# Order of x's loads, of two z tiles' SiLU, and of the first norm's work on ScalarE and VectorE

**Profiler page.** One profiled execution on the slowest core, in us unless ns is written; L12 is line 12 of the kernel. 1 busy time (PEld: TensorE's weight loads), 2 busy tenths in 40 slices (PEclk: granted clock), 3 DMA queues, 4 the chain that ended last, 5 costly groups with the idle time before them and its releaser, 6 DMA issues.

```text
span 1222.3 us, 16210 instructions
## 1 busy us (share of the span) xinstructions
PE 1206.3 (99%) x5941; PEld 1005.5 (82%) x5941; DVE 849.1 (69%) x1570; ACT 643.3 (53%) x1196; POOL 87.0 (7%) x78
## 2 busy tenths in 40 slices
PE   7999999999999999999999999999999999999998
PEld 6998887888878887888788888888888888888887
DVE  4526898899889988999783633334788888884321
ACT  6615788678776879687866532223423323232210
POOL 1000001400051002400120000000000000000000
PEclk9999999999999999999999999999999999999999
DMA  8512243235412542244319333343233333334240
GB/s 244 164 30 74 70 104 87 52 89 102 112 44 70 112 102 64 52 104 104 104 36 306 124 104 104 104 139 120 68 104 90 100 102 89 104 96 135 98 138 35
DMA packets 230148, 124.65 MB, mean 102 GB/s; under 512 B 85197, under 2 KB 209717, under 8 KB 230069
## 3 DMA queue, kind: packets, MB, share of 16 engines
q1 hardware_dynamic: 228167, 120.40, 35.2%
q10 hardware_dynamic: 1902, 3.21, 0.7%
HBM read 110.99 MB, written 12.58 MB: 101 GB/s over the span
## 4 chain that ended last, share of the span: by engine, by line
PE 91%; DVE 4%; ACT 3%; DMA 1%; issue 1%; SPq 0%; ACTq 0%; DVEq 0%
PE g L681 16%; PE g L683 16%; PE g L682 16%; PE g L744 4%; PE g L746 4%; PE g L745 4%; PE t L674 4%; PE s L881 3%; PE ob L897 3%; PE s L1043 2%; PE s L1044 2%; PE s L1042 2%; PE t L803 1%; PE g L1043 1%; PE g L1042 1%; PE t L1042 1%
## 5 line engine op out<-in xcount | busy, mean ns | idle before, releaser
L1115 ACT ACTIVATE w_high<-wraw 128x1024 fp32r<-128x1024 f32 x175 | 184.3, 1058 | 278.7 <-DMA wraw<-in_ffn_w_up 135.7
L1669 DVE TENSOR_TENSOR w_low<-wraw,w_high 128x1024 fp32r<-128x1024 f32 x174 | 218.4, 1258 | 123.2 <-ACT w_high L1115 120.6
L681 PE MATMUL g<-hT_hi,w_high 128*128 128x512 f32 x360 | 156.4, 434 | 1.1 <-DVE hT_lo L1675 1.1
L683 PE MATMUL g<-hT_hi,w_low 128*128 128x512 f32 x360 | 141.2, 392 | 0.0
L682 PE MATMUL g<-hT_lo,w_high 128*128 128x512 f32 x360 | 140.7, 391 | 0.0
L681 PE MATMUL g<-h2T_hi,w_high 128*128 128x512 f32 x352 | 137.4, 390 | 0.1
L682 PE MATMUL g<-h2T_lo,w_high 128*128 128x512 f32 x352 | 137.0, 389 | 0.0
L683 PE MATMUL g<-h2T_hi,w_low 128*128 128x512 f32 x352 | 137.0, 389 | 0.0
L744 PE MATMUL g<-w_high,hT_hi 128*128 128x512 f32 x224 | 95.2, 425 | 0.0
L746 PE MATMUL g<-w_high,hT_lo 128*128 128x512 f32 x224 | 88.4, 394 | 0.0
L745 PE MATMUL g<-w_low,hT_hi 128*128 128x512 f32 x224 | 87.8, 392 | 0.0
(11 more groups left out here) (352 smaller groups left out, 2513.8 us busy)
## 6 DMA issues: line engine op xcount, KB each, us to landing
wraw<-in_w_in SPq DMA_DIRECT2D x140, 256.0 KB, 3.1
wraw<-in_ffn_w_up SPq DMA_DIRECT2D x88, 256.0 KB, 3.3
wraw<-in_ffn_w_down SPq DMA_DIRECT2D x44, 256.0 KB, 3.0
wraw<-in_w_proj_b SPq DMA_DIRECT2D x32, 256.0 KB, 3.3
yT_lo<-spill SPq DMA_DIRECT2D x6, 1024.0 KB, 10.0
spill<-xraw SPq DMA_DIRECT2D x64, 64.0 KB, 2.5
xcx<-spill SPq DMA_DIRECT2D x8, 512.0 KB, 4.1
wraw<-in_w_proj_a SPq DMA_DIRECT2D x16, 256.0 KB, 3.3
```

What stands on the lines that cost most here:

```text
L681: nc.tensor.matmul(gb[par][:, :], w, hi, start=k == 0, stop=False)
L683: return nc.tensor.matmul(gb[par][:, :], wl, hi, start=False, stop=last)
L1115: nc.scalar.activation(whi[slot_of(u)][:, :, :], wraw[u % 2][:, :, :], ACT.Copy).then_inc(w_hi, 1)
L1669: V.tensor_tensor(wlo[slot_of(u)][:, :, :], wraw[u % 2][:, :, :], whi[slot_of(u)][:, :, :].bitcast(F32), ALU.subtract).then_inc(w_lo, 1)
```

**Timings so far.**

| | before |
|---|---|
| time, median of 2 runs | 1223.98 us |
| the profiled execution's own time | 1224.09 us |
| its span | 1222.3 us |
| TensorE matmul busy | 1206.3 us, 99% of the span |
| VectorE busy | 849.1 us, 69% |
| ScalarE busy | 643.3 us, 53% |
| chain of work that ended last, by engine | TensorE 91%, VectorE 4%, ScalarE 3%, DMA 1%, issue 1% |
| load of x, tokens on partitions (`xcx<-spill`, 512 KB, x8) | median 4.1 us from issue to landing |
| store of x (`spill<-xraw`, 64 KB, x64) | median 2.5 us from issue to landing |

**Task.**

```python
def rms_norm(x, w):
    y = x * rsqrt(mean(x * x, axis=-1) + EPS)
    return y * w

h = rms_norm(x, norm1_w)
(q, k_c, v_c, k_s, v_s, k_w, v_w, g_nsa, z, xbc, dt_raw, gate_a, gate_b) = split_columns(h @ w_in, IN_SIZES)
y_a = nsa_mixer(q, k_c, ...)                   # attention, 4 groups of 4 heads
y_b = ssd_mixer(z, xbc, dt_raw, ...)
#   xbc = silu(causal_depthwise_conv(xbc))     -> xs, B, C
#   y = ssd_chunked(xs, dt, a, B, C) + d * xs
#   y = y * silu(z); grouped RMS norm          (4 groups of 512 channels)
merged = sigmoid(gate_a) * (y_a @ w_proj_a) + sigmoid(gate_b) * (y_b @ w_proj_b)
x = x + merged @ w_out
x = x + conv_glu_ffn(rms_norm(x, norm2_w), ...)
```

**Patch.** At the start, SyncE waits for x's second tile before it issues the first weights; the squares and the sum of tile 0 move from ScalarE to VectorE (a product and a reduction in place of an activation that accumulates), the scaling of tile 2 moves from ScalarE to VectorE, TensorE turns the tiles in the order 0, 1, 2, 3, and the high part of weight block 1 is made after the sixth h_high instead of ahead of the first. In each group, the last store of x and both its loads are issued behind the third weights of the seam instead of ahead of them. ScalarE takes the SiLU of z tiles 0 and 1 at the end of unit n = 6, and in the seam that of tiles 2 and 3 alone.

```diff
@@ SyncE
             for i in range(NT):
                 sp.dma_start(xt[:, i, :], x_v[:, i, :]).then_inc(x_loaded[i], 16)
+            sp.wait_ge(x_loaded[1], 16)
             sides(0, w_in_cols(C_GATE, 48), 48, w_in_cols(C_DT, 80), 80)
             halves(1, w_in_cols(C_KC))
...
                     if q == 1:
                         x_out(g, 2)
+                    if q == 2:
                         x_out(g, 3)
                         x_back(g)
@@ TensorE
-                    if 2 in tiles:
+                    if NT - 1 in tiles:
                         last.then_inc(xT_fill, 1)
-                for i in (0, 1, 3, 2):
+                for i in range(NT):
                     pe.wait_ge(xn_ready[i], 1)
@@ ScalarE
-            for i in range(NT):
+            for i in range(1, NT):
                 act.wait_ge(x_loaded[i], 16)
-                if i:
-                    act.wait_ge(sumsq, i)
+                if i > 1:
+                    act.wait_ge(sumsq, i - 1)
                 nc.scalar.activation(sqj[:, :], xt[:, i, :], ACT.Square, accum_out=stat[:, i:i + 1]).then_inc(sumsq, 1)
 
-            def x_scale(i):
-                act.wait_ge(x_rstd, 1 + i // 2)
-                nc.scalar.activation(xt[:, i, :], xt[:, i, :], ACT.Copy, scale=rstd[:, i:i + 1]).then_inc(xn_ready[i], 1)
-
-            x_scale(1)
+            act.wait_ge(x_rstd, 1)
+            nc.scalar.activation(xt[:, 1, :], xt[:, 1, :], ACT.Copy, scale=rstd[:, 1:2]).then_inc(xn_ready[1], 1)
             t_wait(0)
             nc.scalar.activation(pcol[:, 2, :], tb[0][:, 0:P], ACT.Copy).then_inc(t_rel, 1)
             hi(0)
-            x_scale(2)
-            hi(1)
             act.wait_ge(t_rel, 1)
             for k in range(KD):
                 h_high(k)
+                if k == 5:
+                    hi(1)
...
                     for q in ROUND_END.get(n, ()):
                         hi(u0 + OQ + q)
+                    if n == 6:
+                        act.wait_ge(g_rel, u0 + OZ + 2)
+                        nc.scalar.activation(zs[:, 0:2, :], zs[:, 0:2, :], ACT.Silu)
                     if n < 7:
                         scale_widest(n + 1)
...
-                nc.scalar.activation(zs[:, :, :], zs[:, :, :], ACT.Silu).then_inc(z_ready, 1)
+                nc.scalar.activation(zs[:, 2:4, :], zs[:, 2:4, :], ACT.Silu).then_inc(z_ready, 1)
                 am_low(0)
@@ VectorE
+            dve.wait_ge(x_loaded[0], 16)
+            sq0 = cst[0][:, :, :].rearrange("p g t -> p (g t)")
+            seq.done(V.tensor_tensor(sq0, xt[:, 0, :], xt[:, 0, :], ALU.mult))
+            seq.fence()
+            seq.done(V.tensor_reduce(stat[:, 0:1], sq0, AX.X, ALU.add))
+            seq.fence()
             for pair in range(2):
                 cols = slice(2 * pair, 2 * pair + 2)
-                dve.wait_ge(sumsq, 2 * pair + 2)
+                dve.wait_ge(sumsq, 2 * pair + 1)
                 rsqrt(rstd[:, cols], stat[:, cols], 2, 1.0 / D, last=x_rstd)
                 dve.wait_ge(x_rstd, pair + 1)
-                i = 3 * pair
-                V.tensor_scalar(xt[:, i, :], xt[:, i, :], rstd[:, i:i + 1], None, ALU.mult).then_inc(xn_ready[i], 1)
+                for i in ((0,), (2, 3))[pair]:
+                    V.tensor_scalar(xt[:, i, :], xt[:, i, :], rstd[:, i:i + 1], None, ALU.mult).then_inc(xn_ready[i], 1)
```

**Forecast.** The prediction took TensorE, busy nearly all the span, as the bound, so only its few waits could be won back. Sum: 1224.0 - 3.3 (seams) + 0.5 (delayed scaling) - 0.5 (start) = 1220.7 us, range 1217.0 to 1224.5.

**Outcome.** Run time went up by 0.54%.

| | before | after |
|---|---|---|
| time, median | 1224.22 us (1223.85 to 1225.74, 8 runs) | 1230.97 us (1229.72 to 1232.97, 9 runs) |
| ratio, 95% interval | | 1.0054 [1.0043, 1.0065] |
| the profiled execution's own time | 1224.09 us | 1231.89 us |
| its span | 1222.3 us | 1230.2 us |
| TensorE busy | 1206.3 us | 1207.4 us |

The kernel became about 6.7 us slower, half a per cent. TensorE's busy time grew by 1.1 us, the span by 7.9: the loss is waiting.

A forecast was written before the change was run, and what follows sets the result against it.

The forecast's parts named there:

- the arrival of x: First seam: loads issued behind the third weights at 196 to 197 us, x landing at 200.2 to 201 us.
- the store's issue and its receipt: Seam, SyncE's queue: x's last store stands between third weights at 192.81 us and first load's issue at 196 to 197.
- 4.1 us, the median of the two loads' landing times before the change: Seam: time from load issue to landing, 4.1 us, used to put x's arrival at 200.2 to 201 us.
- only at the mask: Seams: the low mask pT_lo, which TensorE waits for, comes about 0.9 us sooner; four seams give 3.3 us.
- The slower case that the prediction named: Seams and start: x returns 2 us later than reckoned in each seam and first weights hold up the start; about 1228 us.
- the 0.72 us scaling: Last unit, ScalarE: about 2.3 us of new work after 1.51 us idle delays this scaling some 0.8 us; 0.5 us lost.
- 3.3 us for the seams: Four seams: gain from the mask coming about 0.9 us sooner in each, before 0.5 us off for the delayed scaling.
- The table load: Seam, ScalarE: 1.28 us of load moves to the last unit, but this saving is probably lost to the moved transfers.
- The start: Kernel start: tile 0's norm on VectorE and scaling of tiles 2 and 3 there gain 0.5 us.
- The weights that wait for x's second tile: Kernel start: first weights held back until x's second tile may eat the start's gain; 0.5 us taken for the start.

**Why the prediction was wrong.**

**The main cause.** The move of x's last store and of both its loads behind the seam's third weights made the kernel slower. The kernel before with only that move took 1232.44 us against 1225.00 us, and the whole change with that move undone took 1221.71 us. The change as a whole took 1230.97 us against 1224.22 us. In each seam ScalarE, free for x's SiLU at 199.3 us in the first, waited for x's halves until 201.75 and 204.23 us, 13.4 us over the eight halves. What ScalarE and VectorE do with or behind x came late, and TensorE waited for it.

**The step that failed** was the arrival of x. The prediction saw that the store and the loads would stand in series behind the weights, and put the loads' issue at 196 to 197 us and x's arrival at 200.2 to 201, which just about met the old start of its SiLU at 200.65. Measured in the first seam, the loads were issued at 198.09, and the halves landed at 201.75 and 204.2. Two terms were too small. For the store's issue and its receipt the prediction had left some 2.2 to 3.2 us, counted from the third weights at 192.81 us and the 0.94 us that their issue took; its four pieces took 2.28 us to issue and another 2.3 us until their receipt freed the loads, 4.6 us in all. And 4.1 us, the median of the two loads' landing times before the change, was used for both, where the second took 5.70 us from its issue in the first seam, and 4.49, 6.12 and 5.05 us in the others, by the chain of waits. The loss of a seam follows the time that ScalarE stood idle for x: 3.9, 2.5, 4.1 and 3.0 us in the four seams, of which TensorE lost 2.2, 0.5, 2.7 and 1.5 us. Putting only the store back ahead of the weights moved the loads' issue to 193.36 us and gave 1221.91 us, so without the store in series even a slower landing did no harm. How much of the loss each of the two terms made, no run shows.

The Trainium skill, on its page DMA: Bandwidth & Descriptors, section "Two DMAs through the same engine are not ordered", says that a DMA which reads what another has written has to wait for that one's completion semaphore. The kernel waits in this way, and the trace shows the price: the loads went out only 2.3 us after the last piece of the store had been issued. No run left the wait out.

**The second gap: what a late x delays.** The prediction reckoned the gain, and so what a late x takes from it, only at the mask, and TensorE in fact waited less for the mask (2.8 us against 3.5). SiLU of B and C stands between x's SiLU and the mask on ScalarE, and TensorE stood 4.2 us for it, a wait that was not there before. Behind it ScalarE copies the attention's output, and VectorE, which stood 2.61 us for that copy in the first seam, scales x for the states only after it; TensorE stood 4.3 us for that x, where it had stood 1.9 us for the copies of B. The slower case that the prediction named, x 2 us later than reckoned in each seam, is near what happened (in the first seam, 0.8 to 1.6 us for the first half and 3.2 to 4.0 us for the second): it was priced at 1228 us with the start late as well.

**What was right.** Taking two z tiles' SiLU and the table load into the last unit does help: alone it took 1222.31 us against 1225.00 us (the spans of the profiled executions differ by 1.8 us). It delays the 0.72 us scaling there by 0.8 us, as forecast, once the sooner start of the kernel after is allowed for, and this cost TensorE 0.9 to 1.0 us of waiting over four groups, where 0.5 was allowed. The prediction had 3.3 us for the seams (four times its 0.9 us would be 3.6) less that 0.5, so 2.8 us; that this is near the measured 1.8 to 2.7 is in part luck. The table load, which the prediction took to be lost to the late x, counts when x is on time: the mask then comes 1.3 us sooner within the seam, not 0.9. But with the whole change and only the transfers put back (1221.71 us), TensorE in the first three seams then stands 1.2 us for VectorE's scaled x, which waits behind the root of the next group's queries and keys. The last seam, which has no such root, gained 1.6 us; the others 0.2 to 0.7 us each.

The start was as forecast, a gain of about half a microsecond: the kernel with the new start, the split and the old transfers took 1221.71 us, that with the split alone 1222.31 us. The weights that wait for x's second tile did not hold anything up there. The first product of the first block began at 16.35 us, against 16.65 before.

**What to carry to other kernels.**

SyncE issued its transfers in the order of the program: the store whose data was ready at 187.73 us went out at 193.49, behind weights that could not go before 192.5. So moving a store behind a load puts every wait of that load ahead of it, and a read-back of that store pays the load's wait, the store's issue, its receipt and its own landing in series, here 10.7 us from the store's first issue at 193.49 to the use of the second half at 204.23. Moving the loads alone cost nothing (1221.91 us against 1221.71), since the store was done by then and x was wanted only 5.7 us after their issue; keep a store whose data is long ready where it was. Before taking an engine's work off a path, look which second engine is next to hold the same consumer: here VectorE's work on the next group's root became the wait and took most of the gain in three seams of four.

**What the runs showed of the hardware that was not expected.**

Loads of 512 KB issued directly behind two weight loads of 256 KB landed later after their issue: a median of 5.6 us (4.5 to 6.8) with only the loads behind the weights, against 4.1 us (3.7 to 4.6) with them ahead. In that kernel the delay was hidden but for 0.7 us. Why they land later stays open: no run took it apart.

A load of ScalarE's table cost some 1.4 us. The load itself took 1.28 us: behind an activation that ended at 191.30 it began at 191.31, and the SiLU followed at 192.61. Before the change, with the load between them, x's SiLU began 2.38 us after the w_high ahead of it (198.29 to 200.67); with the load moved away and x on time it began 0.95 us after it (197.99 to 198.94), 1.43 us sooner. The Trainium skill, on its page ScalarE: Activation LUTs, section "What ACT_TABLE_LOAD costs", gives 1283 ns for the load, with which the trace agrees, and another 1380 ns of drain for every switch, which does not show in these places.
